# The second layer's memory keys and values made after the first layer's output projection, from a stored turned memory

### What does this kernel compute?

```python
mem_n = rmsnorm(mem, mem_norm_g)

def memory_branch(mq, gate, mem_n, w_mem_kv):
    mk, mv = split_cols(mem_n @ w_mem_kv, [MEM_W, MEM_W])       # 1024 + 1024 columns
    s = einsum('bshd,bmhd->bhsm', q, k) * (MEM_DH ** -0.5)
    p = softmax(s)
    return einsum('bhsm,bmhd->bshd', p, v) * silu(gate)

def retention_layer(x, ...):                # layer 1
    h = rmsnorm(x, g);  q, k, v, gate_r, mq, gate_m = split(h @ w_in)
    return x + concat([o_ret, memory_branch(mq, gate_m, mem_n, w_mem_kv[0])]) @ w_out

def dilated_layer(x, ...):                  # layer 2
    h = rmsnorm(x, g);  ..., gate_d, mq, gate_m = split(h @ w_in)
    return x + concat([o_dil, memory_branch(mq, gate_m, mem_n, w_mem_kv[1])]) @ w_out
```

### Which lines change?

The job mem_b moves behind out_a. The normed, turned and split memory (mhi and mlo, 2 MB each) is written to DRAM while mem_a runs and read back while out_a runs; the copy of the keys and values in DRAM goes. The tiles mhi and mlo are overlaid by the results of qkv_a, so ScalarE and VectorE wait for both stores before they go on with its weights. The norm and the turns of the new x are now a side line of mem_b. mem_a takes over the turns on demand, at rate=2. The memory attention of the second layer starts 12 steps into gates_b, not 18; the masks are loaded after it, and some tiles have new places.

```diff
     jobs = [
-        ("mem_b", t["w_mem_kv"][1], KD, blocks_of(0, 2 * MEMW)),
         ("mem_a", t["w_mem_kv"][0], KD, blocks_of(0, 2 * MEMW)),
...
         ("out_a", t["w_out_a"][0], KM, blocks_of(0, D)),
+        ("mem_b", t["w_mem_kv"][1], KD, blocks_of(0, 2 * MEMW)),
         ("mem_q_b", t["w_in_b"][0], KD, blocks_of(4 * D, MEMW)),
...
+        mhi_b, mlo_b = at("mhi_b", 170, [P, KD, S], F32R), at("mlo_b", 186, [P, KD, S], F32R)
+        kvm_b = at("kvm_b", 154, [P, 4096])
...
         def pe_memory_b():
...
-                    yield from pe.wait_ge(kvm_in[b], 0)
+                    yield from pe.wait_ge(taken_a, ("mem_b", b))
+                    yield from pe.wait_ge(taken_d, ("mem_b", b))
...
-            yield from pauses(18)
+            yield from pauses(12)
...
         def pe_program():
...
             def x_norm_a():
-                yield from pauses(16)
+                yield from pauses(24)
                 yield from pe_turns("xa")
             pe.side.append(x_norm_a())
-            yield from pe_linear("mem_b", (mhi, mlo), "mem", True, keys_turned)
-            yield from pe_linear("mem_a", (mhi, mlo), "mem", False, keys_turned, rate=2)
+            yield from pe_linear("mem_a", (mhi, mlo), "mem", True, keys_turned, rate=2)
...
             yield from pe_linear("out_a", (hahi, halo), "mix_a", True)
-            yield from pe_linear("mem_q_b", (hbhi, hblo), "hb", True, all_turned)
+            def x_norm_b():
+                yield from pauses(6)
+                yield from pe_turns("hb")
+            pe.side.append(x_norm_b())
+            yield from pe.wait_ge(mem_back, 1)
+            yield from pe_linear("mem_b", (mhi_b, mlo_b), "mem", False, keys_turned)
+            yield from pe.drain(pe.side)
+            yield from pe_linear("mem_q_b", (hbhi, hblo), "hb", False, all_turned)
...
         def dve_program():
...
-            yield from dve.wait_ge(lin, job_end["mem_a"])
+            yield from dve.wait_ge(mem_kept, 1)
             yield from dve_linear("qkv_a", dve_finish_qkv_a)
...
             yield from dve_linear("out_a", dve_finish_rows("hb", x1, x_res, "x_res", before=gated_all), "mix_a")
-            yield from dve.drain(dve.post)
-            yield from dve.wait_ge(taken_a, ("out_a", NB - 1))
-            yield from dve_parts_rstd("hb", NB)
-            yield from dve.wait_ge(lin, job_end["out_a"])
-            dve_rows("hb", xn_b, x1)
-            yield from dve_linear("mem_q_b", dve_finish_mq_b, "hb")
+            def x_norm_b():
+                yield PAUSE
+                yield from dve.wait_ge(taken_a, ("out_a", NB - 1))
+                yield from dve_parts_rstd("hb", NB)
+                yield PAUSE
+                dve_rows("hb", xn_b, x1)
+                yield from pauses(4)
+                yield from dve_pairs("hb")
+            dve.side.append(x_norm_b())
+            yield from dve_linear("mem_b", dve_finish_kvm)
+            yield from dve.drain(dve.side)
+            yield from dve_linear("mem_q_b", dve_finish_mq_b)
...
         def pool_program():
...
+            def mem_kept_for_b():
+                for i, tile in enumerate((mhi, mlo)):
+                    yield from pool.wait_ge(lo, ("mem", KD // 2 - 1))
+                    load(pool, t["mem_turned"][i], flat(tile[:, :, :]), mem_kept, i)
+                    yield from pauses(4)
+            pool.feeds.append(mem_kept_for_b())
             yield from pool_linear("mem_a")
...
+            def mem_back_for_b():
+                yield from pool.wait_ge(mem_d, ("a", MH - 1, NT - 1, "out"))
+                for i, tile in enumerate((mhi_b, mlo_b)):
+                    yield from pool.wait_ge(mem_kept, 1)
+                    load(pool, flat(tile[:, :, :]), t["mem_turned"][i], mem_back, i)
+                    yield from pauses(8)
+            pool.feeds.append(mem_back_for_b())
             yield from pool_linear("out_a", pool_finish_rows("hb", x1, "x1"))
```

More of the change, by code:

```diff
@@ L313, in program @@
         hkhi, hklo = at("hkhi", 90, [P, KD, S], F32R), at("hklo", 106, [P, KD, S], F32R)
-        kvm_b = at("kvm_b", 142, [P, 4096])
+        mhi_b, mlo_b = at("mhi_b", 170, [P, KD, S], F32R), at("mlo_b", 186, [P, KD, S], F32R)
+        kvm_b = at("kvm_b", 154, [P, 4096])
         mqT_b = at("mqT", 134, [P, 8, S])
-        mix_b = at("mix_b", 158, [P, NT, MIX1])
-        mask = at("mask", 182, [P, NG * 3 * P])
+        mix_b = at("mix_b", 170, [P, NT, MIX1])
+        mask = at("mask", 158, [P, NG * 3 * P])
         mask_rows = [mask[:, 0:NG * P], mask[:, NG * P:3 * NG * P]]
-        pb, pTb = at("pb", 191, [P, S]), at("pTb", 192, [P, S])
+        pb, pTb = at("pb", 194, [P, S]), at("pTb", 195, [P, S])
         pair_kb = (122, 140)
@@ L323, in program @@
         vp = [at(f"vp{i}", kb_ + 12, [P, NT, NG, 2 * P]) for i, kb_ in enumerate(pair_kb)]
-        sm, pTd = at("sm", 191, [P, 6 * P]), at("pTd", 194, [P, 6 * P])
+        sm, pTd = at("sm", 163, [P, 6 * P]), at("pTd", 166, [P, 6 * P])
         psS_flat = psS[:, :, :].rearrange("p a b -> p (a b)")
@@ L400, in program @@
         bias_in, gate_out = signal("bias_in"), signals("gate_out", 2)
-        kvm_out, kvm_in = signals("kvm_out", 4), signals("kvm_in", 4)
+        mem_kept, mem_back = signal("mem_kept"), signal("mem_back")
         res_in = {name: signals(f"{name}_in", NB) for name in ("x_res", "x1_res", "x2_res", "x3r")}
@@ L993, in act_finish_kvm @@
             b, banks = block.number, lin_bank[block.bank]
-            if block.job == "mem_a":
-                yield from act.wait_ge(kvm_out[b], 0)
+            kvm = kvm_a if block.job == "mem_a" else kvm_b
             if b < 2:
-                yield from act_take(block, banks[0][:, :], flat(keys_of(kvm_a)[:, 4 * b:4 * b + 2, :]))
+                yield from act_take(block, banks[0][:, :], flat(keys_of(kvm)[:, 4 * b:4 * b + 2, :]))
             else:
-                yield from act_take(block, banks[0][:, :], values_of(kvm_a)[:, 0, (b - 2) * BLK:(b - 1) * BLK])
+                yield from act_take(block, banks[0][:, :], values_of(kvm)[:, 0, (b - 2) * BLK:(b - 1) * BLK])
             yield PAUSE
@@ L1306, in x_norm_a @@
             def x_norm_a():
-                yield from pauses(8)
+                yield from pauses(16)
                 for b in range(NB):
@@ L1323, in act_program @@
             act.side += [x_norm_a(), find_lambda()]
-            yield from act_linear("mem_b", act_finish_kvm, "mem")
-            yield from act_linear("mem_a", act_finish_kvm, rate=2)
+            yield from act_linear("mem_a", act_finish_kvm, "mem", rate=2)
             yield from act.drain(act.post)
             yield from act.drain(act.side)
-            yield from act.wait_ge(lin, job_end["mem_a"])
+            yield from act.wait_ge(mem_kept, 1)
             yield from act_linear("qkv_a", act_finish_qkv_a)
@@ L1342, in act_program @@
             yield from act_linear("out_a", act_finish_rows("hb", x1), "mix_a")
[L1343 to L1347, removed]
+            def x_norm_b():
+                yield PAUSE
+                yield from act_rstd("hb", NT)
+                yield PAUSE
+                yield from act_rows("hb", xn_b, x1)
+                yield from pauses(4)
+                yield from act_pairs("hb")
+            act.side.append(x_norm_b())
+            yield from act_linear("mem_b", act_finish_kvm)
+            yield from act.drain(act.side)
+            yield from act_linear("mem_q_b", act_finish_mq_b)
             yield from act.drain(act.post)
@@ L1573, in dve_finish_kvm @@
             b, banks = block.number, lin_bank[block.bank]
-            if block.job == "mem_a":
-                yield from dve.wait_ge(kvm_out[b], 0)
+            kvm = kvm_a if block.job == "mem_a" else kvm_b
             if b < 2:
-                yield from dve_take(block, banks[1][:, :], flat(keys_of(kvm_a)[:, 4 * b + 2:4 * b + 4, :]))
+                yield from dve_take(block, banks[1][:, :], flat(keys_of(kvm)[:, 4 * b + 2:4 * b + 4, :]))
             else:
-                yield from dve_take(block, banks[1][:, :], values_of(kvm_a)[:, 1, (b - 2) * BLK:(b - 1) * BLK])
+                yield from dve_take(block, banks[1][:, :], values_of(kvm)[:, 1, (b - 2) * BLK:(b - 1) * BLK])
             yield PAUSE
@@ L2034, in dve_program @@
             dve.side += [x_norm_a(), find_lambda()]
-            yield from dve_linear("mem_b", dve_finish_kvm, "mem")
-            yield from dve_linear("mem_a", dve_finish_kvm, rate=2)
+            yield from dve_linear("mem_a", dve_finish_kvm, "mem", rate=2)
             yield from dve.drain(dve.post)
             yield from dve.drain(dve.side)
-            yield from dve.wait_ge(lin, job_end["mem_a"])
+            yield from dve.wait_ge(mem_kept, 1)
             yield from dve_linear("qkv_a", dve_finish_qkv_a)
@@ L2204, in pool_rows @@
                 yield from pauses(gap)
[L2206 to L2215, removed]
         def pool_finish_rows(name, dst, store):
@@ L2243, in pool_program @@
```

(16 more changed lines are left out.)

### What did one profiled run look like?

The page is one execution under the profiler, slowest core; times in us unless marked ns, Lnnn a source line. Parts: engine busy times, 40 slices in busy tenths (PEclk is TensorE's granted clock), DMA queues, the critical chain, the costliest instruction groups (busy, mean ns, idle before and its releaser), DMA issues.

```text
span 3461.8 us, 49439 instructions
## 1 busy us (share of the span) xinstructions
PE 3306.4 (96%) x20586; PEld 2949.8 (85%) x20586; DVE 2147.7 (62%) x2962; ACT 1445.3 (42%) x1846; POOL 181.1 (5%) x268
## 2 busy tenths in 40 slices
PE   7999999999999999999999898999969999999998
PEld 7988887778789999999999678886647999999786
DVE  6778767766656565555665556565465666666444
ACT  5433444445433333333333355442344444444343
POOL 1100000111000000000000000000000000000000
PEclk9999999999999999999999899999989999999999
DMA  7777765777767777776777466654216566666765
GB/s 272 250 239 248 225 182 177 242 265 235 224 188 238 216 216 222 219 225 210 217 225 218 153 199 190 173 155 115 80 43 206 155 183 184 184 184 183 227 193 158
DMA packets 412673, 685.29 MB, mean 198 GB/s; under 512 B 29424, under 2 KB 192240, under 8 KB 411680
## 3 DMA queue, kind: packets, MB, share of 16 engines
q1 hardware_dynamic: 377216, 551.90, 51.7%
q0 software_dynamic: 35232, 130.22, 12.3%
HBM read 671.52 MB, written 10.50 MB: 197 GB/s over the span
## 4 chain that ended last, share of the span: by engine, by line
PE 89%; DVE 5%; ACT 3%; issue 1%; DMA 1%; POOL 0%; ACTq 0%; DVEq 0%; POOLq 0%
PE lin L531 15%; PE lin L533 14%; PE lin L532 14%; PE lin L522 13%; PE lin L523 12%; PE lin L524 12%; DVE wlo L1433 1%; PE psS L689 1%; ACT whi L916 1%; PE psS L667 1%; PE psS L484 1%; PE psM L553 1%; PE psT L678 1%; PE psS L773 1%; PE psS L602 0%
## 5 line engine op out<-in xcount | busy, mean ns | idle before, releaser
L1433 DVE TENSOR_TENSOR wlo<-raw,whi 128x1024 fp32r<-128x1024 f32 (+2 forms) x1056 | 1279.5, 1213 | 1117.2 <-ACT whi L916 1114.5
L916 ACT ACTIVATE whi<-raw 128x1024 fp32r<-128x1024 f32 (+2 forms) x1056 | 1107.4, 1050 | 1574.3 <-PE lin L533 924.6
L522 PE MATMUL lin<-h2hi,whi 128*128 128x256 f32 x1408 | 399.7, 284 | 3.1 <-DVE h2lo L1454 3.1
L523 PE MATMUL lin<-h2lo,whi 128*128 128x256 f32 x1408 | 399.0, 283 | 0.0
L524 PE MATMUL lin<-h2hi,wlo 128*128 128x256 f32 x1408 | 399.0, 283 | 0.0
L522 PEld LDWEIGHTS lin<-h2hi,whi 128*128 128x128 f32 x1408 | 271.0, 192 | 3.5 <-DVE h2lo L1454 3.5
L523 PEld LDWEIGHTS lin<-h2lo,whi 128*128 128x128 f32 x1408 | 271.0, 192 | 0.0
L524 PEld LDWEIGHTS lin<-h2hi,wlo 128*128 128x128 f32 x1408 | 270.9, 192 | 0.0
L1522 DVE SCALAR_TENSOR_TENSOR acc_x<-raw_ada,csil,acc_x 128x512 f32<-128x512 f32 x360 | 268.2, 745 | 0.0
L522 PE MATMUL lin<-hbhi,whi 128*128 128x256 f32 x896 | 259.9, 290 | 3.0 <-DVE hklo L1465 3.0
L531 PE MATMUL lin<-whi,hahi 128*128 128x512 f32 x640 | 257.2, 402 | 4.6 <-DVE halo L1461 4.1
(11 more groups left out here) (463 smaller groups left out, 6674.1 us busy)
## 6 DMA issues: line engine op xcount, KB each, us to landing
raw_ada<-in_w_ada POOLq DMA_DIRECT2D x192, 512.0 KB, 5.1
raw<-in_w_kv SPq DMA_DIRECT2D x384, 256.0 KB, 3.1
raw<-in_w_up SPq DMA_DIRECT2D x176, 512.0 KB, 3.7
raw<-in_w_in_a SPq DMA_DIRECT2D x128, 512.0 KB, 4.2
raw<-in_w_in_b SPq DMA_DIRECT2D x96, 512.0 KB, 4.4
raw<-in_w_in SPq DMA_DIRECT2D x88, 512.0 KB, 3.8
raw<-in_w_down SPq DMA_DIRECT2D x88, 512.0 KB, 4.2
raw<-in_w_mem_kv SPq DMA_DIRECT2D x64, 512.0 KB, 4.7
```

What stands on the lines that cost most here:

```text
L522: nc.tensor.matmul(out, wh, xhi[:, k, :], start=begins, stop=False)
L523: nc.tensor.matmul(out, wh, xlo[:, k, :], start=False, stop=False)
L916: return nc.scalar.activation(out, in_, ACT.Copy)
L1433: nc.vector.tensor_tensor(wlo[:, j, 0:n], raw[:, u % RAW_SLOTS, 0:n], whi[:, j, 0:n].bitcast(F32), ALU.subtract).then_inc(*split.mark(u))
```

### How fast was the old version?

| | |
|---|---|
| time, median of 3 runs | 3460.55 us (3457.47 to 3461.33) |
| the profiled execution | 3463.13 us, span 3461.8 us |
| TensorE (PE) busy | 3306.4 us, 96% |
| TensorE weight load (PEld) | 2949.8 us, 85% |
| VectorE (DVE) busy | 2147.7 us, 62% |
| ScalarE (ACT) busy | 1445.3 us, 42% |
| GpSimd (POOL) busy | 181.1 us, 5% |
| DMA | 685.29 MB, mean 198 GB/s; 51.7% of 16 engines on SyncE's queue, 12.3% on GpSimd's |
| chain that ended last | PE 89%, DVE 5%, ACT 3%, issue 1%, DMA 1% |

### Faster or slower?

The edit hardly moved the run time (-0.37%).

The changed kernel takes 3448.49 us (median of 6 runs, 3446.84 to 3453.64) against 3462.52 us for the kernel before in the same comparison (3457.47 to 3465.88): a ratio of 0.9963, 95% interval 0.995 to 0.9976. The profiled executions have spans of 3445.7 and 3461.8 us, 16.1 us apart.

The account below looks back on a forecast made before the run. The prediction took the tensor engine as the bound, busy for 96% of the span. Its sum was 3460.5 - 11.5 (norm) - 5 (attention) + 6 (stalls) = 3450 us, leaned to 3449, range 3438 to 3460.

Parts of the forecast that it names:

- The covered norm: Between first output projection and second layer: 11.4 us gap goes, less 1.3 for transposes, plus 1.5 slow clock: about 11.5 us.
- The earlier memory attention: At the end of the second layer's gates: starting six steps earlier leaves about four of ten steps, gaining roughly 5 us.
- The stall in the first memory job: Late stores of 4 MB share the queue with modulation weights, and the next projection's splits wait for them: 5 us lost.
- The read back: Reading the 4 MB of turned memory back from DRAM was to cost 1 us of stall.
- The strongest way to a slower kernel: Stores hold up modulation weights and splits, twice for 12 us each, kernel ends at 3470 us; chance of slower 0.07.

### Why was the prediction right, and where a step of it missed?

The kernel went from 3462.5 to 3448.5 us, a ratio of 0.9963 (0.995 to 0.9976). The forecast was 3449 us, in a range of 3438 to 3460.

**The main cause.** The norm of the new x, its scaling and its first turns had stood alone for 11.4 us between the first layer's output projection and the second layer's first matmul, and TensorE ran at a reduced clock behind it. With the second layer's memory keys and values made at that place, this work is hidden, which is worth about 12 us. With the same jobs, stores and reads, but the norm alone again and the memory job behind the queries, the kernel took 3464.5 us, 1.0007 of the kernel before. Its profiled execution is 19.1 us longer than that of the changed kernel, and 13.3 of these lie between the output projection and the gates. It gains nothing although its memory attention starts early too, because it also has the wait in the first memory job told below.

**The covered norm, forecast at 11.5 us.** Right in mechanism and nearly in size: 11.9 us. That is what the two stretches that the moved job touches lost against the kernel before (253.6 to 241.7 us), once the wait told below was out of the way. The sum took the gap of 11.4 us, less 1.3 us for twelve transposes, and 1.5 us for one slow unit, 4.8 us against 3.3. But the 3.3 us hold four transposes of 0.44 us, and the 4.8 do not: a unit alone takes 2.9, the low clock cost 1.9, and the sum would have been 12.0. The 13.3 us of the kernel with the norm alone are more, because its low clock lasted longer: the matmuls followed each other by 0.21 us, not 0.12, for 5.3 us behind the gap, against 3.6 us in the kernel before. The Trainium skill says in "TensorE: Matmul & The Clock Gate", section "HAM oscillation — how this bites in real kernels", that work behind a long wait starts at the lower clock, so that a wait costs more than its own length. This trace agrees: the granted clock was 0.50 from 787 to 790 us in the kernel before, behind the gap.

**The earlier memory attention, forecast at 5 us.** Right in mechanism, 1.3 us short: starting it 12 steps into the gates, not 18, left one round of it uncovered, where two and the end of a third had been. The stretch from the gates to the first key-value projection fell from 195.8 to 189.5 us, 6.3 us, and with the start at 18 put back it was 195.7 and the kernel took 3455.7 us.

**The stall in the first memory job, forecast at 5 us for the stores.** Here a step failed. Its size was met, its cause was not. The step was that 4 MB of stores late in the job hold up the modulation weights and the waiting splits. What the chain showed instead is VectorE standing 6.1 us for four small lambda vectors of the second block: the side line, now advanced two steps per unit from the start, reached them at 99.1 us, and GpSimd issued their load from 100.1 us on, so that they landed at 105.2. TensorE idled 2.9 us, and the granted clock was 0.89 and 0.94 in the two windows of 10 us from 100 us on. With the lambda line begun ten steps later, and both stores in place, the kernel took 3444.2 us, 4.3 us less. With only one of the two stores as well it took 3443.6, no difference that the runs can tell from none; the traces put the second store at 0.4 us. The argument for a stall, that the stage would ask for over 400 GB/s, did not hold: with the lambda line later it was given 400 GB/s in one window of 10 us, with TensorE busy for 9.82 of them.

**The read back, forecast at 1 us.** Of the right size, and seen only at times. In the changed kernel TensorE had no wait from 560 to 690 us, and while the second tile was read it was busy for 50.00 of 50 us at a full clock. But ScalarE stood 14.5 us for weights from 585 to 690 us, and the weights rounded ahead of TensorE only just covered that: in the other kernels with both stores, which have the same code there, TensorE waited 0.2, 0.7 and 1.5 us.

**The sum.** The forecast was -11.5 - 5 + 6 = -10.5, and it leaned 1 us lower; by the traces it is -11.9 (norm) - 6.3 (attention) + 4.3 (lambda wait) = -13.9, against 14.0 measured in the times and 16.1 in the spans, of which 2.6 lie in the part that was not changed. The norm's term was short by 0.4 us and the attention's by 1.3; the 5 us of the stores were about 0.4, and a wait that the forecast had not seen took their place with 4.3. That the total came so near owes something to this exchange. The strongest way to a slower kernel, stores that stall the splits twice for 12 us, did not come: in the changed kernel the stores landed after 7.9 and 11.7 us, and 0.3 us of idle time from 130 to 140 us is all that TensorE showed of them.

### What carries over to other kernels?

Independent work with its inputs ready is worth most where a serial chain leaves the bottleneck engine idle, and its worth is the gap plus the slow clock behind it (here 11.4 us less 1.3 for work that stays, plus 1.9). Look there first, and then at the bytes: here 4 MB more, half out and half back, left the DMA engines just enough room. When a side line is made to run faster, look at every wait in it: a load that was long there at the old pace can be issued after its reader at the new one, and here the wait for it also held up the weights behind it on VectorE. When a forecast of a stall turns out to be of the right size, follow the chain to its cause all the same; here this was worth another 4.3 us for one number in the program.

### What did the runs show of the hardware that was not expected?

- With 2 MB stores from GpSimd's queue beside SyncE's weight loads, the core moved 400 GB/s in a window of 10 us at a DMA share of 1.01 (the kernel with the lambda line later), and TensorE lost 0.18 us there and 0.20 in the next window. The Trainium skill gives about 358 GB/s as a core's part of the memory when both cores of a pair stream ("DMA: Bandwidth & Descriptors", section "Measured (HBM→SBUF, 128 partitions, SWDGE, issued from GpSimd)"), and 435 GB/s as the ceiling on the SBUF side (same page, section "Where 436 GB/s comes from"). Here one core ran the program, and the 400 lies between the two.
- At that load single transfers stretch: beside the read back of the second tile, one load of 512 KB of weights took 12.9 us, where their median over the job was 5.1 (the kernel with the norm alone).
- Behind a wait of 2.9 us TensorE ran at the lower clock for a while: its pieces of the chain followed each other by 0.43 us from 108.9 to 111.0 us and by 0.23 us from 111.5 on (chain of the changed kernel). The wait was not all of the pause: the 16 matmuls ahead of it, from 103.35 us on, had one column each. The wait cost 2.9 us, the clock most of the other 1.4.
- The same norm in front of the same kind of matmuls did not cost the same clock twice: 3.6 us at the low level in the kernel before and 5.3 us in the kernel with the norm alone, one profiled execution of each.
